# Delta rule: the key-query products behind the second merge level, the solver's columns in four parts around the masked copies

**Profiler page.** How to read it: one execution, slowest core, us unless ns; L and a number is a source line. 1 busy time by engine, 2 the same in 40 slices (tenths; PEclk the granted TensorE clock), 3 DMA queues, 4 the chain that set the end, 5 groups by cost and what they waited for, 6 DMA issues and landing times. The chain is left out here.

```text
span 4560.7 us, 52207 instructions
## 1 busy us (share of the span) xinstructions
PE 3676.5 (81%) x18322; PEld 2914.3 (64%) x18322; DVE 2624.2 (58%) x3030; ACT 1944.7 (43%) x2407; POOL 798.8 (18%) x674
## 2 busy tenths in 40 slices
PE   5999796457868199999599999878589766999982
PEld 3888463157856178887477777365377555877762
DVE  3210676446644689997633342678433346988875
ACT  2110353334432177776322222473254215777762
POOL 0000301023322013222300000223233011211113
PEclk7999897678989599999699999588599887999996
DMA  5221704654333299998622221335521618999995
GB/s 205 83 85 48 251 10 153 245 144 127 102 141 115 78 353 397 397 396 303 200 79 88 79 69 54 95 125 187 195 69 49 155 70 297 392 392 392 392 345 205
DMA packets 457994, 862.37 MB, mean 189 GB/s; under 512 B 91648, under 2 KB 201408, under 8 KB 451664
## 3 DMA queue, kind: packets, MB, share of 16 engines
q1 hardware_dynamic: 418880, 750.01, 46.4%
q0 software_dynamic: 26704, 92.08, 5.7%
q10 hardware_dynamic: 12224, 17.83, 1.1%
HBM read 710.54 MB, written 144.56 MB: 187 GB/s over the span
## 5 line engine op out<-in xcount | busy, mean ns | idle before, releaser
L1453 DVE TENSOR_TENSOR exp_w_rest<-exp_raw,exp_w_top 128x2048 fp32r<-128x2048 f32 x402 | 911.9, 2290 | 189.3 <-ACT exp_w_top L1359 186.5
L1359 ACT CAST exp_w_top<-exp_raw 128x2048 fp32r<-128x2048 f32 x402 | 767.6, 1916 | 294.0 <-DMA exp_raw<-in_moe_w 107.1
L1260 PE MATMUL exp_up<-exp_w_top,exp_xt_top 128*128 128x512 f32 x1072 | 426.7, 398 | 8.4 <-DVE exp_xt_rest L1458 5.5
L1262 PE MATMUL exp_up<-exp_w_top,exp_xt_rest 128*128 128x512 f32 x1072 | 424.0, 396 | 0.0
L1261 PE MATMUL exp_up<-exp_w_rest,exp_xt_top 128*128 128x512 f32 x1072 | 423.6, 395 | 0.0
L3364 PE MATMUL proj_acc<-proj_h_top,proj_w_top 128*128 128x512 f32 (+1 forms) x848 | 333.4, 393 | 14.0 <-DVE proj_h_rest L3257 8.2
L3365 PE MATMUL proj_acc<-proj_h_rest,proj_w_top 128*128 128x512 f32 (+1 forms) x848 | 322.4, 380 | 0.0
L3366 PE MATMUL proj_acc<-proj_h_top,proj_w_rest 128*128 128x512 f32 (+1 forms) x848 | 322.3, 380 | 0.0
L1260 PEld LDWEIGHTS exp_up<-exp_w_top,exp_xt_top 128*128 128x128 f32 x1072 | 204.9, 191 | 53.8 <-issue 10.6
L1261 PEld LDWEIGHTS exp_up<-exp_w_rest,exp_xt_top 128*128 128x128 f32 x1072 | 205.1, 191 | 44.1
L1262 PEld LDWEIGHTS exp_up<-exp_w_top,exp_xt_rest 128*128 128x128 f32 x1072 | 204.7, 191 | 44.5
(11 more groups left out here) (573 smaller groups left out, 8464.8 us busy)
## 6 DMA issues: line engine op xcount, KB each, us to landing
exp_raw<-in_moe_w SPq DMA_DIRECT2D x210, 1024.0 KB, 13.4
exp_raw<-in_w_gate SPq DMA_DIRECT2D x64, 1024.0 KB, 9.4
exp_raw<-in_w_up SPq DMA_DIRECT2D x64, 1024.0 KB, 8.3
exp_raw<-in_w_down SPq DMA_DIRECT2D x64, 1024.0 KB, 8.8
proj_raw<-in_w_in SPq DMA_DIRECT2D x39, 1024.0 KB, 5.3
conv_w<-in_w_mod SPq DMA_DIRECT2D x24, 1024.0 KB, 10.7
scratch_rows<-exp_y POOLq DMA_DIRECT2D x35, 512.0 KB, 6.5
gdn_x<-scratch_g_t SPq DMA_DIRECT2D x20, 768.0 KB, 7.5
```

What stands on the lines that cost most here:

```text
L1260: pe.matmul(out, l_top, w_top[s][:, cs], start=(kk == 0), stop=False)
L1262: last = pe.matmul(out, l_rest, w_top[s][:, cs], start=False, stop=(kk == n_k - 1))
L1359: act.copy(w_top[slot(at, u, Q)][:, :], raw[slot(at, u, R)][:, :]).then_inc(top_done, 1)
L1453: dve.tensor_tensor(w_rest[s][:, :], raw[slot(at, u, R)][:, :], w_top[s][:, :].bitcast(F32), ALU.subtract).then_inc(rest_done, 1)
```

**Timings so far.**

- median of 3 runs: 4556.4 us (4552.8 to 4557.3)
- profiled execution: its own time: 4562.45 us
- profiled execution: span of the core: 4560.7 us
- TensorE (PE) busy: 3676.5 us, 81% of the span
- VectorE (DVE) busy: 2624.2 us, 58%
- ScalarE (ACT) busy: 1944.7 us, 43%
- GpSimd (POOL) busy: 798.8 us, 18%
- mean granted TensorE clock: 0.88
- first to last solver column in the trace: 935 to 1262 us

**Task.**

```python
def gdn_chunked(q, k, v, g, beta, s0, need_out):
    ...
    a_mat = jnp.eye(CHUNK, dtype=f32) + bc[..., None] * jnp.einsum('nbhid,nbhjd->nbhij', kc, kc) * dec_strict
    rhs = jnp.concatenate([(bc * jnp.exp(Gc))[..., None] * kc, bc[..., None] * vc], axis=-1)
    sol = lax.linalg.triangular_solve(a_mat, rhs, left_side=True, lower=True, unit_diagonal=True)
    w, ub = sol[..., :dk], sol[..., dk:]
    ...
        aqk = jnp.einsum('nbhid,nbhjd->nbhij', qc, kc) * dec_incl

        def step(s, xs):
            w_n, ub_n, kd_n, gl_n, qd_n, aqk_n = xs
            u = ub_n - jnp.einsum('bhcd,bhde->bhce', w_n, s)
            o = jnp.einsum('bhcd,bhde->bhce', qd_n, s) + jnp.einsum('bhij,bhje->bhie', aqk_n, u)
            return gl_n * s + jnp.einsum('bhcd,bhce->bhde', kd_n, u), o
    ...
```

**Patch.** The order of instructions is changed on two engines; no instruction is added, taken away or altered. On TensorE the key-query products come behind the second level's last products instead of ahead of them. On VectorE the right side of the state's update comes ahead of the coupling; the solver's columns stand in parts of 4, 3, 5 and 3 instead of 3, 3, 3 and 6; the second masked copy and the attention product stand ahead of the last three columns instead of behind the solver's end.

```diff
@@ TensorE
                     turn_T(i, 1)
                     state_out(n)
                     U(i, 1)
+                    TET(i, 1)
                     key_query(m)
-                    TET(i, 1)
                     turn_T(i, 2)
                     U(i, 2)
                     TET(i, 2)
@@ VectorE
                 for n in range(-3, NT):
                     i, m, s = n + 1, n + 3, n + 2
+                    right_side(n)
                     coupling(m)
-                    right_side(n)
                     solve_start(s)
-                    solve(s, (15, 14, 13))
+                    solve(s, (15, 14, 13, 12))
                     merge(i, 0)
-                    solve(s, (12, 11, 10))
+                    solve(s, (11, 10, 9))
                     queries(i)
-                    solve(s, (9, 8, 7))
                     state(n)
-                    solve(s, (6, 5, 4, 3, 2, 1))
+                    solve(s, (8, 7, 6, 5, 4))
+                    merge(i, 1)
+                    attention(m)
+                    solve(s, (3, 2, 1))
                     solve_end(s)
-                    attention(m)
-                    merge(i, 1)
                     merge(i, 2)
```

**Forecast.** TensorE's wait for the second masked copy, reached late by VectorE, was taken to bound the delta rule; 8 x 2.0 - 1 = 15 us off gave 4542 us from 4556, range 4529 to 4553.

**Outcome.** Run time stayed within half a per cent, down by 0.2%.

The changed kernel takes 4551.1 us (median of 18 runs, 4544.3 to 4560.8), the kernel before 4559.2 us (18 runs, 4552.8 to 4573.6): ratio 0.998, 95% interval 0.9973 to 0.9988. The time fell by some 8 us, not by 15.

What follows compares the result with a forecast made beforehand.

Steps and rivals of the forecast that it cites:

- The bound: In a delta-rule step TensorE waits 5.53 us for the second masked copy; bringing it forward gives 3.5 us.
- What is not kept: Per step: solver ends about 2 us later, 4.0 us slack shrinks, first product waits about 1.5 us, gain 2.0 us.
- The move of the key-query products: On TensorE, these products move into what is left of the gap ahead of the third level; TensorE loses nothing.
- The step that failed: Over the whole loop: eight steps gain 2.0 us each, the last hand-over loses about 1 us, 15 us together.
- The way to the other side: Stores and reloads stretch by another 2 us, meeting the next step's transfers; time stays at 4556 us; within 0.2% 0.22.

**Why the time fell by 8 us and not by 15.**

The main cause of the outcome: a step of the loop, which handles one tile, is now as long as a loop of dependences, and this loop is only 2.1 us shorter than the step was (34.25 instead of 36.35 us). In it VectorE's solver ends, the solved blocks go to DRAM and come back (the reload), TensorE's first products of the next step need them, and the masked copy behind these lets VectorE go on to the next blocks. The second merge level's masked copy, which the change brings forward, gave TensorE back 3.7 us of waiting in a step (5.53 to 1.82), but the same move makes the solver end 1.7 us later, and TensorE now waits 1.92 us for the reload. Counted from one step's first-level masked copy to the next step's, there are nine hand-overs; in the last two, where TensorE has less work to cover the reload, the change costs 5.7 us, 3.7 of them through a granted clock of 0.50 behind the waits. Seven hand-overs, the first with the start of the loop, gave 13.9 us, two took back 5.7: 8.2 us in the trace, ratio 0.998 (0.9973 to 0.9988) in the times.

Runs show it. With the attention product moved behind the solver's end, and the masked copy left where the change put it, the loop took another 9.4 us less (342.6 instead of 352.0 us, the whole kernel 0.9959 of the time before): the solver's end sets the step. With the old order kept in the last two steps that solve, the part from the first masked copy of step 6 on took 82.7 us instead of 89.1.

Point by point:

- *The bound was named rightly.* The prediction said that TensorE waits for the second masked copy (5.53 us) because VectorE comes to it only behind its solver columns. Bringing it forward was worth 3.5 us in the prediction; the wait fell by 3.7.
- *What is not kept was named rightly.* It said that the solver would end about 2 us later, that the slack ahead of the reload would be used up, that the first product would wait about 1.5 us, and that a step would gain 2.0. The trace has a wait of 1.92 us in that step and a gain of 2.1. From the solver's end to the first product it took 9.83 us (1151.13 to 1160.96); the rows of the kernel before gave 9.9 up to the landing (1155.83 to 1165.7). The sum of the loop shows what set the gain: from the first-level masked copy 18.7 us to the solver's end, 9.8 to the first product and 5.7 to the next such copy, against 17.0, 13.8 and 5.5 before. The 4.0 us of slack ahead of the first product are gone, less 1.7 and 0.2 that the other parts grew. That 2.1 came out so near to 2.0 is in part luck: the solver ended 1.7 us later and not 2.0, and the products behind the reload took 0.2 more.
- *The move of the key-query products was put at nothing, rightly.* With VectorE's order changed alone the kernel took 0.998 of the time before (0.997 to 0.999), with TensorE's alone 0.9998 (0.9989 to 1.0007).
- *The step that failed is the end of the loop.* The prediction counted eight steps of 2.0 us and a last hand-over of -1. Only seven hand-overs have the gain (1.4 and 12.5, together 13.9 us); the eighth lost 3.1 and the last 2.6. Of the 6.8 us between 15 and 8.2, that is 5.1 in the eighth and 1.6 in the last. Had the slack been read there, it would have shown: in the kernel before, the load for step 7 was issued at 1236.84 and the first product stood at 1240.50, 3.7 us later with 2.8 for the landing, so 0.9 us of slack where a middle step has 4.0; for step 8 TensorE already waited (0.22 us). Ahead of their first products these steps have no key products of a further tile (1.8 us), and the third level's second group of products starts 3.4 and 3.2 us behind its first instead of 4.7 in the middle, so less covers the reload.
- *A cost was left out: the clock.* Of the 5.7 us, 2.7 is the later end of the solver (2.0 and 0.7), 0.7 came back in a shorter way from there to the first product, and 3.7 is the clock: TensorE sat idle for 5.25 and 5.04 us ahead of the first products, the granted clock behind these waits was 0.50 (1.2 GHz), and the time from the first product to the masked copy was 7.4 and 7.5 us instead of 5.5 and 5.65. In the run with the old order at the end the same products came without a gap, the granted clock was 1.00, and the time was 5.5 and 5.6 us again.
- The Trainium skill says in "TensorE: Matmul & The Clock Gate", in the section on the HAM clock gate, that the throttled clock is the state to which an idle TensorE falls back, and that activity releases it. The trace agrees for the two long waits: 0.50 behind 5 us of idle. The length of the last wait alone does not tell, though: in one step of the changed kernel the clock was 1.00 behind 1.92 us of idle, and 0.57 in the third level's first group a little behind one of 1.82 (3.43 us instead of 2.0).
- *The way to the other side came in one step only.* The prediction's strongest way to no gain was stores and reloads slower by 2 us through collisions. The loads landed 2.9 us after their issue (2.8 before), and the load was issued 7.0 to 7.1 us behind the solver's end in every step of both kernels but one. In that one, between steps 2 and 3 of the changed kernel, it took 8.65 us, TensorE waited 2.73 us for the load, and the hand-over was 36.1 us long; what held the stores up is not shown. It still counts as a gain of 1.8, because the kernel before was long there too (37.9 us, with a group of products at a granted clock of 0.56).

So the mechanism and its size per step held in the middle of the loop, and the forecast of 4542 us was too low because the end of the pipeline was counted like its middle and the clock there was left out.

**What to carry to other kernels.**

When a wait on one engine is removed by moving work of another, look for what that move pushes back, and follow it round to the next iteration: here the wait that went was 3.7 us, but the way that closes the loop, 9.8 us through DRAM, had only 4.0 us of slack, 1.7 of these went to a solver that ends later, and 2.1 were kept. Read the slack of that way in the first and last steps of the pipeline too, since steps that lack a part of the work have less to cover it, and an idle TensorE there can pay a second time by its clock (1.85 us behind each wait of 5 us here). Work that nothing waits for soon, like the attention product here, belongs behind the end of the chain that closes the loop: moving that one line gained another 9.4 us in the trace, about as much as the change itself (8.2).

**What was not expected of the hardware.**

Idle time can cost TensorE more than its length, and where it stands decides who pays. Behind a wait of 5 us for the masked copy (the order of before) the third level's first group of products ran at a mean granted clock of 0.65, three microseconds instead of two, and in some steps its second group was slow too (0.56 in one step of the kernel before, 37.9 us for that step instead of 36.3; four such steps with TensorE's order changed alone). In the changed order such a slow group, 3.48 us at a granted clock of 0.55, leaves the step at 34.4 us, since the reload comes later anyway. Behind a wait of 5 us for the reload the slow clock stands in the loop itself and costs 1.85 us each time.

A larger piece of the loop was left alone by the change. In a step in the middle, six operations of the solver right behind the first-level masked copy take 1.15 to 1.31 us each, and later ones of the same sizes 0.21 to 0.22. Timelines of VectorE and of GpSimd after the change:

```profile
1133.95 1.31 DVE L881 TENSOR_TENSOR gdn_step_out<-gdn_C,gdn_X 64x55 f32<-64x55 f32 x1
...
1145.73 0.21 DVE L881 TENSOR_TENSOR gdn_step_out<-gdn_C,gdn_X 64x55 f32<-64x55 f32 x1
```

```profile
1133.92 2.50 POOL L598 TENSOR_TENSOR gdn_beG<-gdn_eGr,gdn_Brow 128x512 f32<-128x512 f32 x2 [11.01 <-ACT gdn_eGr L935]
1136.38 2.50 POOL L604 TENSOR_TENSOR gdn_kbg<-gdn_x,gdn_beG 128x512 f32<-128x512 f32 x2
1138.84 2.50 POOL L591 TENSOR_TENSOR gdn_decu<-gdn_dec,k_upto 128x512 f32<-128x512 f32 x2
```

The slow ones end at 1141.42, GpSimd's at 1141.34; in the kernel before both stand between 1140.36 and 1147.85. The difference adds up to some 6 us of the 18.7 from the first-level masked copy to the solver's end. No run moved GpSimd's work, so the cause is not shown.
